# Quarters of a unit in the loop over experts: gelu, diagonals and TensorE's rows by fours, gathers waiting on a running count

**Trace summary.** How to read it: one execution, slowest core, us unless ns; L and a number is a source line. 1 busy time by engine, 2 the same in 40 slices (tenths; PEclk the granted TensorE clock), 3 DMA queues, 4 the chain that set the end, 5 groups by cost and what they waited for, 6 DMA issues and landing times. The chain is left out here.

```text
span 2764.2 us, 31572 instructions
## 1 busy us (share of the span) xinstructions
PE 2407.6 (87%) x9950; PEld 1613.0 (58%) x9950; DVE 2043.4 (74%) x3782; ACT 769.8 (28%) x1080; POOL 1057.6 (38%) x1144
## 2 busy tenths in 40 slices
PE   6989887788678989888777779999999999998998
PEld 4666333333235675333333336888878898887787
DVE  7886788788787876778778886667776656655765
ACT  3322011011012321100110114346543444345443
POOL 1335777777772346777777770002000000000000
PEclk9999988888999999888889889999999999999999
DMA  9689999999999689999999996664466656652564
GB/s 347 253 324 359 409 410 410 410 409 410 410 397 365 249 300 377 409 410 410 410 409 410 409 399 213 194 180 120 142 178 190 191 161 176 188 176 68 158 184 137
DMA packets 424192, 812.71 MB, mean 294 GB/s; under 512 B 26024, under 2 KB 262130, under 8 KB 424094
## 3 DMA queue, kind: packets, MB, share of 16 engines
q0 software_dynamic: 147968, 537.84, 49.2%
q1 hardware_dynamic: 276126, 273.62, 31.3%
HBM read 810.32 MB, written 1.05 MB: 294 GB/s over the span
## 5 line engine op out<-in xcount | busy, mean ns | idle before, releaser
L1823 PE MATMUL ps<-weight_ring,arena 128*128 128x512 f32 x1640 | 827.4, 664 | 248.5 <-PEq L1820 135.1
L1823 PEld LDWEIGHTS ps<-weight_ring,arena 128*128 128x128 f32 x1640 | 345.7, 215 | 724.4 <-issue 724.4
L2571 DVE CUSTOM_DVE_ANT_0 arena<-arena,ps 128x1024 f32<-128x1024 f32 x384 | 455.9, 1218 | 163.6 <-DMA arena<-in_peer_u,expert 145.0
L1462 PE MATMUL ps<-hT_pair,w_hi 128*128 128x512 f32 x1312 | 461.3, 396 | 7.6 <-PEq L1851 7.5
L2128 DVE TENSOR_TENSOR ring_lo<-weight_ring,w_hi 128x3072 fp32r<-128x3072 f32 (+1 forms) x102 | 325.4, 3191 | 172.2 <-DVEq L2127 172.2
L758 POOL DMA_INDIRECT weight_ring<-in_peer_v,expert x390 | 373.1, 957 | 120.8 <-issue 67.9
L752 POOL DMA_INDIRECT arena<-in_peer_u,expert x360 | 342.5, 951 | 133.2 <-issue 52.7
L1461 PE MATMUL ps<-hT_pair,ring_lo 128*128 128x256 f32 x1148 | 320.2, 279 | 0.0
L1462 PEld LDWEIGHTS ps<-hT_pair,w_hi 128*128 128x128 f32 x1312 | 240.4, 188 | 57.5 <-issue 10.4
L920 ACT ACTIVATE w_hi<-weight_ring 128x3072 fp32r<-128x3072 f32 (+1 forms) x102 | 267.9, 2627 | 8.6 <-ACTq L919 8.4
L1127 ACT ACTIVATE acts<-dots 128x8 f32<-128x8 f32 x64 | 13.2, 209 | 867.6 <-ACTq L1126 867.6
(11 more groups left out here) (404 smaller groups left out, 3918.6 us busy)
## 6 DMA issues: line engine op xcount, KB each, us to landing
weight_ring<-in_w_ada SPq DMA_DIRECT2D x48, 1024.0 KB, 7.3
weight_ring<-in_ffn_w_gate SPq DMA_DIRECT2D x88, 512.0 KB, 4.0
weight_ring<-in_ffn_w_up SPq DMA_DIRECT2D x88, 512.0 KB, 5.3
weight_ring<-in_ffn_w_down SPq DMA_DIRECT2D x88, 512.0 KB, 5.9
weight_ring<-in_peer_wq SPq DMA_DIRECT2D x16, 1024.0 KB, 9.4
weight_ring<-in_w_in SPq DMA_DIRECT2D x14, 1024.0 KB, 8.2
weight_ring<-in_rg_w_in SPq DMA_DIRECT2D x12, 896.0 KB, 5.2
weight_ring<-in_w_out SPq DMA_DIRECT2D x8, 1024.0 KB, 7.3
```

The lines of the kernel that those rows point to most:

```text
L1462: ins = mm(both, w_high, s_pair, start=(k == 0), stop=last)
L1823: ins = mm(ps[:, 2 * t + c, :], diag[:, k, :], v_place(l, k)[:, c * N:(c + 1) * N], start=False, stop=False, skip_group_check=True)
L2571: ins = v.tensor_tensor_reduce(out=row, in0=row, in1=h_rows(t), scale=1.0, scalar=0.0, op0=ALU.mult, op1=ALU.add, accum_out=dots[:, g, j:j ...
```

**Starting point.**

| what | value |
|---|---|
| median of 3 runs | 2772.93 us (2770.57 to 2772.98) |
| the profiled execution | 2765.93 us, its span 2764.2 us |
| TensorE busy (PE) | 2407.6 us, 87% |
| VectorE busy (DVE) | 2043.4 us, 74% |
| GpSimd busy (POOL) | 1057.6 us, 38% |
| gathers' queue | 537.84 MB, 49.2% of 16 engines |
| loop over experts, layer 0 and 1 | about 230 to 864 us and 1040 to 1674 us |

**Computes.**

```python
def peer_ffn(h, w_q, sub_keys, expert_u, expert_v):
    ht = h.reshape(n_tok, d)
    q = (ht @ w_q).reshape(n_tok, PEER_HEADS, PEER_QDIM)
    s1 = jnp.einsum('thd,kd->thk', q[..., :half], sub_keys[0])
    s2 = jnp.einsum('thd,kd->thk', q[..., half:], sub_keys[1])
    v1, i1 = lax.top_k(s1, PEER_TOPK)      # 16 of 128 keys
    v2, i2 = lax.top_k(s2, PEER_TOPK)
    cand = v1[..., :, None] + v2[..., None, :]         # 16 * 16 pairs
    cidx = i1[..., :, None] * PEER_NKEYS + i2[..., None, :]
    top, pos = lax.top_k(cand, PEER_TOPK)
    eidx = jnp.take_along_axis(cidx, pos, axis=-1)     # 16 of 16384 experts
    gate = jax.nn.softmax(top, axis=-1)
    u = expert_u[eidx]
    act = jax.nn.gelu(jnp.einsum('td,thkd->thk', ht, u), approximate=False)
    return jnp.einsum('thk,thkd->td', gate * act, expert_v[eidx])
```

**Change tried.** Gelu, the gate's multiplication, the diagonals and TensorE's hand-over go by four rows instead of eight. The four diagonals of a quarter are one multiplication with broadcast operands, after a small one of gate and gelu. TensorE waits once for four rows. Unit by unit GpSimd waits on the values 1 to 16 of the count of free places and takes 16 off at the end, instead of taking one off before every gather.

```diff
 
                 def unit_rows(p):
                     for k in range(TOPK):
-                        u_row(p, k)
-                        v_row(p, k)
+                        pool.wait_ge(u_free, k + 1)
+                        g.indirect_dma_start(u_place(l, k), None, A["peer_u"],
+                                             bass.IndirectOffsetOnAxis(expert[:, p, k:k + 1], 0)).then_inc(u_in[k], 16)
+                        pool.wait_ge(v_free, k + 1)
+                        g.indirect_dma_start(v_place(l, k), None, A["peer_v"],
+                                             bass.IndirectOffsetOnAxis(expert[:, p, k:k + 1], 0)).then_inc(v_in[k], 16)
+                    pool.sem_inc(u_free, -TOPK)
+                    pool.sem_inc(v_free, -TOPK)
 
                 def weights_used():
                     pool.wait_ge(experts_open, 1)
...
-                def gelu(half):
+                def gelu(quarter):
                     act.wait_ge(dots_ready, 1)
                     act.sem_inc(dots_ready, -1)
-                    a.activation(acts[:, half, :], dots[:, half, :], ACT.Gelu).then_inc(acts_ready, 1)
+                    a.activation(acts[:, quarter, :], dots[:, quarter, :], ACT.Gelu).then_inc(acts_ready, 1)
 
                 a.activation(h_rows(0), h[:, 0, :], ACT.Copy).then_inc(h_beside, 1)
...
                     mm(ps[:, b, :], zeros[:], h[:, 0, 0:N], start=True, stop=False, skip_group_check=True)
                 def row(t, k, landed):
 
-                    pe.wait_ge(diag_ready, 1)
-                    pe.sem_inc(diag_ready, -1)
+                    if k % QTR == 0:
+                        pe.wait_ge(diag_ready, 1)
+                        pe.sem_inc(diag_ready, -1)
                     pe.wait_ge(v_in[k], landed * 16)
                     for c in range(2):
                         ins = mm(ps[:, 2 * t + c, :], diag[:, k, :], v_place(l, k)[:, c * N:(c + 1) * N],
...
                         for p in range(2):
                             for k in range(TOPK):
                                 row(t, k, i * 2 + (l * UNITS + t * EXPERT_HEADS + p + 1))
-                                if k % GRP == GRP - 1:
+                                if k % QTR == QTR - 1:
                                     fan(pe, diag_free)
                     if t == 1:
                         for p in range(2):
                             rows = TOPK - LATE_ROWS if p == 1 else TOPK
                             for k in range(rows):
                                 row(t, k, l * UNITS + UNITS - 1 + p)
-                                if k == GRP - 1 or k == rows - 1:
+                                if k % QTR == QTR - 1 or k == rows - 1:
                                     fan(pe, diag_free)
                     fan(pe, y_ready)
 
...
                 def dot_rows(t, n, g, rows):
 
                     for j in rows:
-                        row = u_place(l, g * GRP + j)
-                        dve.wait_ge(u_in[g * GRP + j], (n + (l * UNITS + 1)) * 16)
+                        row = u_place(l, g * QTR + j)
+                        dve.wait_ge(u_in[g * QTR + j], (n + (l * UNITS + 1)) * 16)
                         ins = v.tensor_tensor_reduce(out=row, in0=row, in1=h_rows(t), scale=1.0, scalar=0.0,
                                                      op0=ALU.mult, op1=ALU.add, accum_out=dots[:, g, j:j + 1])
-                        if j < GRP - 1:
+                        if j < QTR - 1:
                             ins.then_inc(u_free, 1)
-                    if GRP - 1 in rows:
+                    if QTR - 1 in rows:
                         ins.then_inc(dve_steps, 1)
                         dve.wait_ge(dve_steps, steps.next())
                         dve.sem_inc(u_free, 1)
...
 
                     dve.wait_ge(acts_ready, 1)
                     dve.sem_inc(acts_ready, -1)
+                    v.tensor_tensor(dots[:, g, :], gate[:, g * QTR:(g + 1) * QTR], acts[:, g, :], ALU.mult).then_inc(dve_steps, 1)
                     dve.wait_ge(diag_free, 1)
                     dve.sem_inc(diag_free, -1)
-                    for j in range(GRP - late):
-                        k = g * GRP + j
-                        v.tensor_scalar(diag[:, k, :], ident[:], acts[:, g, j:j + 1], gate[:, k:k + 1], ALU.mult, ALU.mult).then_inc(diag_ready, 1)
-
-                def half_unit(t, n, p, g, late=0):
-
-                    dot_rows(t, n, g, range(GRP))
-                    if g == 0:
-                        gates_of(p)
-                    diagonals(g, late)
+                    dve.wait_ge(dve_steps, steps.next())
+                    v.tensor_tensor(diag[:, g * QTR:(g + 1) * QTR - late, :], ident[:].unsqueeze(1).to_broadcast([P, QTR - late, P]),
+                                    dots[:, g, 0:QTR - late].unsqueeze(2).to_broadcast([P, QTR - late, P]), ALU.mult).then_inc(diag_ready, 1)
+
+                def half_unit(t, n, p, half, late=0):
+
+                    for g in (2 * half, 2 * half + 1):
+                        dot_rows(t, n, g, range(QTR))
+                        if g == 0:
+                            gates_of(p)
+                        diagonals(g, late if g == QTRS - 1 else 0)
 
                 def unit(t, n, p, scored):
 
...
 
                 dve.wait_ge(h_beside, 1)
                 dve.sem_inc(h_beside, -1)
-                dot_rows(0, 0, 0, range(GRP // 2))
+                dot_rows(0, 0, 0, range(QTR))
                 head_scored()
                 keys_of(1)
                 best_pairs(1)
-                dot_rows(0, 0, 0, range(GRP // 2, GRP))
-                dot_rows(0, 0, 1, range(GRP))
+                for g in range(1, QTRS):
+                    dot_rows(0, 0, g, range(QTR))
                 head_scored()
                 keys_of(2)
                 gates_of(0)
-                diagonals(0)
-                diagonals(1)
+                for g in range(QTRS):
+                    diagonals(g)
                 dve.sem_inc(dve_steps, -steps.reset())
                 with dve.Fori(0, EXPERT_HEADS // 2 - 1) as i:
                     for p in (1, 0):
```

More of the change, by code:

```diff
@@ L56 @@
 GRP = 8
+QTR = 4
+QTRS = TOPK // QTR
 D_FF = 2816
@@ L146, in program @@
         gate = sb("gate", [P, TOPK])
-        dots = sb("dots", [P, 2, GRP])
-        acts = sb("acts", [P, 2, GRP])
+        dots = sb("dots", [P, QTRS, QTR])
+        acts = sb("acts", [P, QTRS, QTR])
         rnn_rows = sb("rnn_rows", [8 * R_CHUNKS, RC])
@@ L1135, in _ @@
                         gate_exp(1)
-                        gelu(0)
-                        gelu(1)
+                        for quarter in range(QTRS):
+                            gelu(quarter)
                     key_products(head - 1)
@@ L1148, in _ @@
                         gelu(0)
+                        gelu(1)
                         gate_exp(1 - p)
-                        gelu(1)
+                        gelu(2)
+                        gelu(3)
                 gelu(0)
+                gelu(1)
                 gate_exp(0)
-                gelu(1)
+                gelu(2)
+                gelu(3)
                 norm_x_tile(0, h[:, 0, :])
@@ L2088, in _ @@
             dve.sem_inc(v_free, V_SLOTS)
-            dve.sem_inc(diag_free, 2)
+            dve.sem_inc(diag_free, QTRS)
             dve.wait_ge(pos_loaded, 16)
@@ L2660, in _ @@
                 dve.sem_inc(dve_steps, -steps.reset())
-                dve.wait_ge(diag_free, 1)
+                dve.wait_ge(diag_free, 2)
                 for one in slot_free if more else slot_free[:SLOTS // 2]:
@@ L2665, in _ @@
                 beside = h[:, 1, :]
-                v.tensor_tensor(dots[:, 0, :], gate[:, GRP:TOPK], acts[:, 1, :], ALU.mult).then_inc(dve_steps, 1)
-                dve.wait_ge(dve_steps, steps.next())
                 for k in range(TOPK - LATE_ROWS, TOPK):
@@ L2670, in _ @@
                     if k == TOPK - LATE_ROWS:
-                        ins = v.tensor_scalar(beside, v_place(l, k), dots[:, 0, k - GRP:k - GRP + 1], None, ALU.mult)
+                        ins = v.tensor_scalar(beside, v_place(l, k), dots[:, k // QTR, k % QTR:k % QTR + 1], None, ALU.mult)
                     else:
-                        ins = v.scalar_tensor_tensor(beside, v_place(l, k), dots[:, 0, k - GRP:k - GRP + 1], beside, ALU.mult, ALU.add)
+                        ins = v.scalar_tensor_tensor(beside, v_place(l, k), dots[:, k // QTR, k % QTR:k % QTR + 1], beside, ALU.mult, ALU.add)
                     ins.then_inc(dve_steps, 1)
```

**Predicted.** The prediction took the kernel, where the change acts, to be bound by the gathers' bandwidth. It summed -4 + 2.2 + 1 to about -1 us and forecast 2771.5 us, range 2763 to 2778.

**Effect.** The edit hardly moved the run time (+0.23%).

The changed kernel takes 2773.25 us (median of 40 runs, 2768.26 to 2780.33), the kernel before, run beside it, 2767.04 us (40 runs, 2762.72 to 2775.30): 6.2 us more, ratio 1.0023, 95% interval 1.0017 to 1.0028. It is slower. The profiled execution took 2778.78 us (span 2776.9 us) against 2765.93 us (span 2764.2 us): 12.7 us more in span, so the traces show about twice the difference of the medians.

A forecast was written before the change was run, and what follows sets the result against it.

The forecast's parts named there:

- +2.2 us of delays on VectorE: Over two layers: experts of a layer's last unit chosen some 0.5 us later, a layer's first diagonal about 0.6 us later.
- The interior of the loops: In each layer's loop the gathers' bandwidth sets the pace; a unit of 32 gathers stays at about 40.9 us.
- The feared loss of 0.8 us in every unit: Strongest way to slower: late choice of experts drains the queue in all 32 units, about 2790 us; slower had chance 0.09.
- VectorE's cost: Per unit, multiplications and two more round trips to gelu add about +0.8 us, inside the idle time before VectorE's dots.
- The gain at a layer's end: TensorE starts its last unit a quarter earlier and no longer ends last: about 2 us a layer, -4 us.
- The collision with the next weights: At a layer's end, weights released up to 2.6 us earlier share bandwidth with the last v rows: about +0.5 us a layer.

**Why the prediction was wrong.**

The forecast summed -4 us at the ends of the layers, +2.2 us of delays on VectorE and +1 us of shared bandwidth to about -1 us, no change. Measured are +6.2 us, ratio 1.0023 (1.0017 to 1.0028): slower, where no change was given the chance of 0.76 and slower 0.09; the interval reaches a little below the 0.2% that parted the two. That 2773.25 us lies inside the stated range (2763 to 2778) and close to the 2771.5 us forecast is luck: the kernel before measured 2767.04 us beside it and not the 2772.93 us from which the forecast started.

**The interior of the loops: right.** The forecast said that the gathers' bandwidth sets the pace, so that neither VectorE's new work nor GpSimd's cheaper waits move a unit. A unit took 41.0 to 41.1 us before and after, at 409 to 410 GB/s. The running count alone measured 1.0003 (0.9995 to 1.0012), and a gather in the loop still took 0.94 us with 0.30 us before it. The feared loss of 0.8 us in every unit did not come. The Trainium skill, DMA: Bandwidth & Descriptors, in "Where 436 GB/s comes from", gives 435 GB/s as the ceiling of the ports, which the 410 GB/s of the trace keep to. For a load from HBM it names a limit of about 358 GB/s, half of what a stack gives its two cores; the 410 GB/s of this kernel, which runs on one core, pass it, and the measurement decides.

**VectorE's cost: about right in size; its price in time is not shown.** The multiplication for four diagonals took 0.69 us and the small one 0.16 us, forecast as 0.69 + 0.2. The experts of a layer's last unit were chosen 46.5 and 45.6 us after those of the unit before it (layer 0 and 1), where it had been 46.0 and 44.7: 0.5 and 0.9 us later, forecast as 0.5. The first diagonals of layer 1 came 0.9 us later after the loop's start, forecast as 0.6. With all dots of a half made before its diagonals, which removes the extra round trips to gelu but also makes TensorE start its last unit late again, the kernel was not faster (1.0031).

**The gain at a layer's end, forecast at 2 us a layer: nearly all of it lost again.** This is the first step that failed. The forecast took VectorE's own sum over the last V rows (done at 1671.6 us in layer 1) as fixed and let the final addition follow it, since TensorE would be ready. TensorE was ready: the addition came 0.55 and 0.37 us behind the sum (layer 0 and 1), where it had waited 1.76 and 2.17 us for TensorE. But the sum itself ended later. Counted from the landing of the last unit's first U row, it ended after 46.0 and 45.1 us (in a second trace of the changed kernel) instead of 44.6 and 43.7. So the final addition came 46.6 and 45.5 us after that landing, and 46.4 and 45.9 us in the kernel before (up to 47.5 and 46.3 in other traces with the old diagonals): a loss of 0.2 us in one layer and a gain of 0.4 in the other, where the forecast had 4 - 1 = 3 us of gain for both together. In layer 0 the collision with the next weights made the sum late. In layer 1 the greater part, 1.0 us, stays when the weights are held back; there V row 13 lands 2.2 us behind row 12 and not 1.3, just behind a transfer of 8 KB on a queue that the profile calls instruction, which in the kernel before started after the last V row had landed.

**The collision with the next weights, forecast at 0.5 us a layer: mis-sized in layer 0.** The 0.5 us had no row behind it. TensorE, now early, releases the places for the next weights earlier (2.8 us, counted from the last unit's first gather, forecast as up to 2.6), and these loads share bandwidth with the last V rows: in layer 1 they start 5.1 us ahead of VectorE's work on row 13 where it was 0.95. Held until V row 12 has landed, VectorE's sum comes 1.3 us earlier in layer 0 and 0.5 in layer 1, and the kernel measures 1.0011 (1.0002 to 1.0020) instead of 1.0023. By these ratios that is about half of the loss, though the intervals just overlap and the ends of the loops show only 1.8 us of it. Holding them to the last V row gave 1.0018 (1.0009 to 1.0027): the weights then come too late.

**The parts outside the loops: missing from the forecast.** This is the second step that failed: the sum counted only the loops. The loops as a whole are 1.6 us longer in the trace, all of it in loop 0, which differs by 3.0 us between two traces of the kernel before; loop 1 is 0.2 us shorter. With the weights held both are as long as before, and the kernel still measures 1.0011. Its trace has 3.0 us more between the loops (126.1 against 123.1), in stages that are instruction for instruction the same; the changed kernel has 3.7 us more there and 7.1 us behind them, and its second trace repeats that. Three traces of kernels with the old separate diagonals stay within 0.5 us of 123.1 and 1090.4. In the changed kernel the added time goes with a lower granted clock of TensorE: 0.92 for 0.97 between the loops. One place, in two windows of 3 us each, first before, then changed:

```profile
core 0: us, PE busy (x) PEld busy (x) DVE busy (x) ACT busy (x) POOL busy (x), PEclk, DMA share, GB/s
2252.00:2255.00 3.00, 2.55 (x23) 2.49 (x22) 1.70 (x1) 1.82 (x2) 0.00 (x0) 1.00 0.71 232
2255.00:2258.00 3.00, 3.00 (x27) 3.00 (x26) 2.29 (x1) 0.75 (x2) 0.00 (x0) 1.00 1.18 319
```

```profile
2260.00:2263.00 3.00, 0.83 (x8) 0.77 (x8) 2.84 (x2) 2.18 (x2) 0.00 (x0) 1.00 0.72 227
2263.00:2266.00 3.00, 3.00 (x18) 3.00 (x17) 1.74 (x1) 0.00 (x0) 0.00 (x0) 0.55 1.16 337
```

and the product of TensorE that follows the idle stretch, before and changed:

```profile
2254.00 0.35 PE L1451 MATMUL ps<-hT_pair,w_hi 128*128 128x256 f32 x1 [0.45 <-PEq L1508]
```

```profile
2262.66 0.35 PE L1465 MATMUL ps<-hT_pair,w_hi 128*128 128x256 f32 x1 [2.17 <-PEq L1522]
```

TensorE stands idle 2.17 us instead of 0.45, as a gain row landed for VectorE 1.7 us later after its issue, and then its products run at a granted clock of 0.55, close to the lower of its two levels (1.2 of 2.4 GHz), where they had run at 1.00. The Trainium skill, TensorE: Matmul & The Clock Gate, in Part 1, puts the half clock down to how busy the array was just before; by that rule, the trace agrees. This place alone costs 3.3 us in the trace (from 1.2 to 4.6 us behind, counted from the final addition), and all traces of kernels with quarters have it, none of the others. The gain row's own stretch, from issue to landing (KB, us to landing), before and then changed, shows what is beside it:

```profile
gain_pre<-in_ffn_pre_g SPq DMA_DIRECT2D x1, 512.0 KB, 6.1
```

```profile
q8 instruction: 1, 0.02, 0.9%
...
gain_pre<-in_ffn_pre_g SPq DMA_DIRECT2D x1, 512.0 KB, 7.8
```

In all six traces of kernels with quarters a transfer of 16 KB on a second instruction queue starts 3.9 to 4.4 us after the gain row's issue, and the row lands after 7.6 to 7.9 us. In the other four none starts in the first 5 us, and it lands after 6.1 to 6.2 us. The two go together in ten traces; that one causes the other is not shown.

**The cause, then:** the change wins almost nothing in the loops, since the last V rows and not TensorE now set their end. Of the 6.2 us lost, the earlier release of the next weights costs about half in the timed runs (1.0023 to 1.0011 when held, with intervals that just overlap). The rest is left by subtraction to stages outside the loops, which the change doesn't touch: the trace shows 10.8 us there, 3.7 between and 7.1 behind the loops, at a lower granted clock. That is more than the medians have room for. With gelu, the multiplication and TensorE's wait taken back to eight rows the trace is 16.2 us longer and the median only about 3 us; so the share of these stages in an execution without a profile is argued and not shown. Open are also whether the instruction transfers explain the other steps outside the loops (the stages' code stands at other addresses and starts at other times, and no run separated the two), and what puts one gather more on the way in the loops.

**What to carry to other kernels.**

Where a transfer was the bound, a finer hand-over between engines could only win at the ends of the stage, and there the question was which load lands last, not which engine ends last. A time counted from the issue of a transfer shifts when the queue before it is longer; count from a landing. An engine that gets ready earlier also frees places earlier: look at what that release starts, and whether it shares bandwidth with the loads that are still awaited; a wait for one of them was cheap here. And for a forecast of some tenths of a per cent, untouched stages belong into the range: neither their clock nor the moment of their instruction transfers is a constant.

**What the runs showed that was not expected.**

- Untouched stages repeat to 0.5 us over three traces of kernels with the old diagonals, and are 7 us longer in most of the others. The same kernel, with the weights held to row 12, had 1091.2 us behind the loops in one execution and 1098.0 in another, on another chip; the last stretch of it took 490.96 us at a granted clock of 0.99 and 496.48 at 0.97. The Trainium skill, TensorE: Matmul & The Clock Gate, in Part 1, says that the ramp varies from run to run with the phase of the gate; the two traces are in keeping with it, but do not show the phase.
- The mean granted clock of the whole run did not fall but rose, from 0.938 to 0.943 (0.941 and 0.949 in the second traces): in loop 1 it was 0.94 instead of 0.89, where the gathers set the pace and a higher clock bought nothing. The clock has to be read stretch by stretch.
- A multiplication with broadcast operands for four diagonals of 128 columns took 0.69 us, four separate ones 4 x 0.27 = 1.07 us (an eighth of 2.14 us each); for eight it took 1.23 us.
- Leaving out one semaphore instruction before each gather did not shorten the 0.30 us between two gathers.
